# Modulation pages ahead of both layers' first projection product, and three small moves at the two ends of a hybrid decoder step

**Profile.** How to read it: one execution, slowest core, us unless ns; L and a number is a source line. 1 busy time by engine, 2 the same in 40 slices (tenths; PEclk the granted TensorE clock), 3 DMA queues, 4 the chain that set the end, 5 groups by cost and what they waited for, 6 DMA issues and landing times.

```text
span 1592.7 us, 38054 instructions
## 1 busy us (share of the span) xinstructions
PE 1556.1 (98%) x17094; PEld 975.9 (61%) x17094; DVE 529.0 (33%) x1244; ACT 190.8 (12%) x524; POOL 69.8 (4%) x118
## 2 busy tenths in 40 slices
PE   7999999999999999999999999999999999999997
PEld 3887798999998877944444444444444444445554
DVE  4568267656556672741101101110111011101133
ACT  3123213111112232131000000000000000000000
POOL 1115000000000110010000000000000000000010
PEclk9999999999999999999999999999999999999999
DMA  9998979786359754579999999999999999999995
GB/s 361 358 368 262 302 265 333 262 273 213 128 173 332 243 176 153 174 300 373 413 409 394 417 418 402 418 415 405 418 404 414 417 404 418 416 403 418 409 390 194
DMA packets 174360, 535.43 MB, mean 336 GB/s; under 512 B 12535, under 2 KB 101413, under 8 KB 161394
## 3 DMA queue, kind: packets, MB, share of 16 engines
q1 hardware_dynamic: 158274, 494.58, 81.2%
q0 software_dynamic: 8784, 29.03, 5.5%
q10 hardware_dynamic: 7136, 9.34, 1.8%
HBM read 517.53 MB, written 15.82 MB: 335 GB/s over the span
## 4 chain that ended last, share of the span: by engine, by line
PE 92%; DMA 4%; DVE 3%; ACT 1%; issue 1%; SPq 0%; ACTq 0%; DVEq 0%
PE banks L2107 35%; PE banks L1294 19%; PE banks L2128 17%; PE banks L1651 7%; DMA ring<-in_w_exp_up 3%; PE banks L1570 2%; PE banks L1959 2%; PE banks L1942 2%; PE banks L1786 1%; PE banks L1326 1%; PE banks L1729 1%; DMA ring<-in_w_ada 1%; ACT hT L952 0%; PE banks L1700 0%; PE banks L1496 0%
## 5 line engine op out<-in xcount | busy, mean ns | idle before, releaser
L2107 PE MATMUL banks<-ring,area 128*32 128x448 f32 x3072 | 301.8, 539 | 1.5 <-DMA ring<-in_w_exp_up 0.8
L2107 PE MATMUL banks<-ring,xT 128*32 128x448 f32 x3072 | 301.5, 539 | 1.3 <-DMA ring<-in_w_exp_up 1.3
L631 DVE TENSOR_TENSOR area<-banks,area 128x448 f32<-128x448 f32 x48 | 45.8, 954 | 572.4 <-ACT area L1252 572.4
L2128 PE MATMUL banks<-area 128*32 128x256 f32 x3840 | 226.2, 379 | 1.8 <-issue 1.8
L2107 PEld LDWEIGHTS banks<-ring,xT 128*32 128x32 f32 x3072 | 106.0, 110 | 164.4 <-issue 154.6
L2107 PEld LDWEIGHTS banks<-ring,area 128*32 128x32 f32 x3072 | 100.9, 110 | 171.1 <-issue 162.0
L2128 PEld LDWEIGHTS banks<-area 128*32 128x32 f32 x3840 | 129.3, 110 | 110.0 <-issue 46.4
L1651 PE MATMUL banks<-hT,ring 128*128 128x264 f32 x512 | 119.6, 387 | 0.0
L1252 ACT ACTIVATE area<-banks 128x448 f32<-128x448 f32 x48 | 26.1, 545 | 774.7 <-PE banks L2107 774.7
L1651 PEld LDWEIGHTS banks<-hT,ring 128*128 128x128 f32 x512 | 95.4, 190 | 17.2 <-ACT area L1072 1.3
L2128 PE MATMUL banks<-ring,area 128*32 128x256 f32 x1536 | 89.3, 379 | 0.7 <-DVE area L639 0.6
(11 more groups left out here) (375 smaller groups left out, 1322.9 us busy)
## 6 DMA issues: line engine op xcount, KB each, us to landing
ring<-in_w_exp_gate SPq DMA_DIRECT2D x128, 896.0 KB, 13.7
ring<-in_w_exp_up SPq DMA_DIRECT2D x128, 896.0 KB, 15.8
area<-in_w_exp_down SPq DMA_DIRECT2D x62, 1024.0 KB, 15.0
ring<-in_w_ada SPq DMA_DIRECT2D x96, 512.0 KB, 9.0
ring<-in_w_in SPq DMA_DIRECT2D x32, 1024.0 KB, 13.0
ring<-in_w_exp_down SPq DMA_DIRECT2D x32, 1024.0 KB
area<-in_w_exp_down SPq DMA_DIRECT2D x31, 512.0 KB
ring<-in_w_ff_gate SPq DMA_DIRECT2D x11, 1024.0 KB, 8.8
```

The lines of the kernel that those rows point to most:

```text
L631: dve.tensor_tensor(F["act_tok"][:, t, :].rearrange("p (i n) -> p n i", i=BODY), bank[3 + t][:, 0:SLICE].rearrange("p (n i) -> p n i", i=B ...
L2107: mm = pe.matmul(bank[t + 3 * half][32 * g:32 * g + 32, 0:SLICE], tokens[:, t, 32 * r:32 * r + 32], w[half][:, SLICE * g:SLICE * (g + 1)], ...
L2128: mm = pe.matmul(bank[6 + t // 2][32 * q:32 * q + 32, (t % 2) * S:(t % 2 + 1) * S], FFN["actT"][:, m % 2, t, 32 * i:32 * i + 32], wide(at) ...
```

**Old kernel.**

| | before |
|---|---|
| time, median of 3 runs | 1600.09 us (1595.65 to 1601.2) |
| the profiled execution's own time | 1594.39 us |
| its span | 1592.7 us |
| TensorE busy, share of the span | 1556.1 us, 98% |
| VectorE, ScalarE, GpSimd busy | 33%, 12%, 4% |
| DMA moved, mean rate | 535.43 MB, 336 GB/s |

**Computes.**

```python
mod = jax.nn.silu(c) @ w_ada_l + b_ada_l              # c: 1 prompt row and 8 sample rows; w_ada_l: 1024 x 6144
sh1, sc1, gt1, sh2, sc2, gt2 = jnp.split(mod, 6, axis=-1)
h = rms_norm(x, g_mix_l) * (1 + sc1) + sh1
q, k, v, u, g = in_proj(h, w_in_l, ...)               # 1024 x 4096
x = x + gt1 * (merged_branches(q, k, v, u, g) @ w_out_l)
h2 = rms_norm(x, g_ffn_l) * (1 + sc2) + sh2
f = swiglu(h2, ...) if layer == 0 else moe_swiglu(h2, ...)   # dense 1024 x 2816, then top 2 of 8 experts of 3584
x = x + gt2 * f
```

**Modification.**

1. Layer 0's pages 16 to 19 stand ahead of the first pair of w_in, in the list and on TensorE, where they wait until VectorE has read pages 0 to 15 out of the bank (`mod_out`). `later_ada` spreads the other twelve: none, two, two, two, four, two.
2. Layer 1's pages 24 to 31 leave the feed-forward of layer 0 and stand ahead of layer 1's first pair, behind pages 32 to 39. VectorE reads them in `early_mod`, with one transpose and one addition more there; the read in the feed-forward covers eight pages instead of sixteen.
3. The DMA of the samples' rows of `c` is the first of ScalarE's queue instead of the third of SP's.
4. Each of the six last gathers waits for the one before it, and `add_picked` stands behind the sixteen turns instead of inside the last expert's.
5. The samples' output is made in two halves over two banks each, instead of four quarters.

```diff
-        LATER_ADA = (16, 18, 20, 22, 24, 28, 32)
+        LATER_ADA = (20, 20, 22, 24, 26, 30, 32)
...
-            return range(14 + 2 * i, 16 + 2 * i) if 1 <= i <= 8 else range(0)
+            return range(14 + 2 * i, 16 + 2 * i) if 1 <= i <= 4 else range(0)
...
-                for n in range(16):
+                for n in range(20):
                     yield ada_page(l, n)
             else:
-                for n in range(32, 40):
+                for n in itertools.chain(range(32, 40), range(24, 32)):
                     yield ada_page(l, n)
...
-                    if b == 0 and e == E - 1:
-                        dve.wait_ge(s.y_got, 16 * 6)
-                        dve.wait_ge(s.gate_tok_out, 5)
-                        for i in range(3):
-                            add_picked(i)
+                dve.wait_ge(s.y_got, 16 * 6)
+                dve.wait_ge(s.gate_tok_out, 5)
+                for i in range(3):
+                    add_picked(i)
                 dve.wait_ge(s.d_used, BODY * TURNS)
...
-                for q in range(4):
-                    n = slice(S * q, S * q + S)
-                    dve.wait_ge(s.y_mm, 3)
-                    base(dve.tensor_tensor(y_out[0:NS, 2, n], bank[(6, 7, 3, 4)[q]][0:NS, 0:S], gate_tok_s[:, n], ALU.mult))
-                    dve.tensor_tensor(y_out[0:NS, 2, n], y_out[0:NS, 2, n], x_tok_s[:, n], ALU.add).then_inc(s.final_out, 1)
+                dve.wait_ge(s.y_mm, 3)
+                for half, b in ((0, 6), (1, 3)):
+                    n = slice(512 * half, 512 * half + 512)
+                    base(dve.tensor_tensor(y_out[0:NS, 2, n].rearrange("p (a n) -> p a n", a=2), banks[0:NS, b:b + 2, 0:S],
+                                           gate_tok_s[:, n].rearrange("p (a n) -> p a n", a=2), ALU.mult))
+                    dve.tensor_tensor(y_out[0:NS, 2, n], y_out[0:NS, 2, n], x_tok_s[:, n], ALU.add).then_inc(s.final_out, 2)
...
-            sp.dma_start(PRO["c_tok"][1:NC, :], A["c_sample"]).then_inc(s.c_in, 16)
...
                 for j in range(2):
+                    if i or j:
+                        pool.wait_ge(s.y_got, 16 * (2 * i + j))
                     pool.indirect_dma_start(picked[j][i], None, y_rows,
...
         def _(act):
+            act.dma_start(PRO["c_tok"][1:NC, :], A["c_sample"]).then_inc(s.c_in, 16)
             act.dma_start(PRO["x_tok"], A["x_prompt"][0].rearrange("(i p) d -> p i d", p=P)).then_inc(s.tokens_in, 16)
...
+            pe.wait_ge(s.mod_out, 1)
+            for n in range(16, 20):
+                modulation(0, n, 0)
...
-                    for n in range(34, 40):
+                    for n in itertools.chain(range(34, 40), range(24, 32)):
                         modulation(1, n, 0)
...
-                        read_mod(1, 6, 16, 31, w_sum[:, 3072:3584]).then_inc(s.mod_out, 1)
+                        read_mod(1, 6, 16, 23, w_sum[:, 3072:3072 + S], 8).then_inc(s.mod_out, 1)
...
                     if l:
+                        step(read_mod(l, 0, 24, 31, mod_spare[:, S:2 * S], 8))
                         read_mod(l, 0, 32, 39, mod_spare[:, 0:S], 8).then_inc(s.mod_out, 1)
```

More of the change, by code:

```diff
@@ L9 @@
 from contextlib import ExitStack
+import itertools
 import numpy as np
```

**Outcome.** The kernel now needs 0.52% more time.

The changed kernel takes 1605.42 us, median of nine runs (1602.5 to 1608.89); the kernel before, in nine runs on the same chip, 1596.86 us. The ratio is 1.0052, 95% interval 1.0041 to 1.0063: some 8.3 us slower. The forecast was 1607.6 us and slower. The profiled execution took 1608.89 us, the longest of the nine, so its trace shows 14.4 us more than the profiled execution of before, and not all of that is in the middle of the runs.

The account below looks back on a forecast made before the run. TensorE's work bounds the kernel, with holes of 2.0 and 1.7 us ahead of the layers' first products. Terms +1.5 - 3.9 + 10.2 + 1.7 - 1.5 - 0.5 = +7.5 us gave 1607.6 us, range 1604 to 1612.

Parts of the forecast that it names:

- the gathers' -1.5: Kernel's end: gathers one by one relieve the expert pages, -1.5 us (0 to -3.1); additions end 1.4 us before L649.
- Layer 0, forecast +1.5: Layer 0's first product: four pages delay its weight pair to 37.9 us, start 3.5 later, 2.0 saved later: +1.5 us.
- the slow stretch: Behind a TensorE idle hole: lower clock lengthens the first product; unchanged in layer 0, +1.7 us expected in layer 1.
- Feed-forward, -3.9: Layer 0's feed-forward: loses layer 1's eight pages from between its pairs, 0.86 + 3.00 = -3.9 us.
- Layer 1, +10.2 and +1.7: Layer 1's first product: pair lands at 491.8 us, start 10.2 us later, then 1.7 us more from a slow clock.
- The ring: Ahead of layer 1: slots free only at 475.5 us, so four pages and the pair wait; pair lands at 487.2.
- The collision: Ahead of layer 1: GpSimd's key pages share the DMA engines with SP's, moving the pair from 487.2 to 491.8 us.
- a sign that the prediction itself had named: Kernel's end: the prediction is wrong if VectorE's additions of the gathered rows end behind the last product.
- rival C: Kernel's end: the chain of gathers is late, landing at 1572 us; +15.6 us, 1615.7 us; chance 0.10.
- The samples' end, -0.5: Samples' output: eight instructions taking 3.1 us become four taking 2.6, -0.5 us (0 to -0.6).
- Rival A: Both layers' first products: pages late, but little; about +0.5 us, 1600.6 us, no change; chance 0.28.
- rival B: Both layers' first products: pages fill the holes as the pairs land in time; -8.7 us, 1591.4 us; chance 0.12.

Follow-up runs that it names:

- run 6: Kernel before, with only four pages (28 to 31) instead of eight moved in front of layer 1's first product: ratio 0.9988, -1.9 us.
- run 7: Kernel before, with layer 1's eight pages moved and GpSimd's loads of layer 1 held until the first weight pair has landed: ratio 1.0015, +2.4 us.
- run 2: Kernel before, with only layer 1's eight pages moved out of the feed-forward to ahead of layer 1's first product: ratio 1.0040, +6.4 us.
- run 11: Kernel before, with four layer 1 pages moved, GpSimd's loads held, the two-bank samples' end and the gathers one by one: ratio 0.9983, 1594.25 us.
- run 4: Changed kernel with the gathers and their additions put back as they were: 1605.51 us, ratio 1.0050 to the kernel before.
- run 12: Changed kernel measured once more, unchanged: 1604.88 us, ratio 1.0064 to the kernel before.
- run 8: Kernel before, with four pages ahead of layer 1's first product and GpSimd's loads held until the first weight pair has landed: ratio 0.9981, 1593.86 us.
- run 1: Kernel before, with only layer 0's four pages put in front of its first product: ratio 1.0003.
- run 3: Kernel before, with only the gathers one by one and their additions behind the last turn: ratio 0.9995.
- run 5: Kernel before, with only the c rows at the head of ScalarE's queue and the samples' end by two banks: ratio 1.0006.

**Why the prediction was right, and where it was not.**

The total came within 1 us of the forecast's +7.5, and part of that is luck: layer 0 and the feed-forward were each some 0.6 us below their terms, and the gathers' -1.5 did not come. The step that carries the sum, layer 1, was right.

**Layer 0, forecast +1.5.** Right in mechanism. The pair landed at 37.8 (asked for at 21.2, 16.6 us on the way), for 37.9 forecast, and the hole and the slow stretch stayed. It came to 0.6 to 1.2 us in the four traces with these pages, against the trace of before: from the start of the first product to layer 0's branch product the kernel saved 2.6 us and not the 2.0 of the sum (143.86 instead of 146.43). The size is not settled, as the branch product starts between 180.5 and 182.3 us in nine traces without the pages, run 6's without the slow stretch left out.

**Feed-forward, -3.9.** Mis-sized: -4.45. The sum took the matmuls of the pages alone; the instructions behind each group of pages were also 0.2 us longer (1.10 instead of 0.90 us), for three pairs. The chain of waits before, from 335 to 385 us, has both kinds:

```profile
341.43 1.10 PE banks L1326 x8
...
347.93 0.90 PE banks L1326 x8
```


**Layer 1, +10.2 and +1.7.** Right, and both of its causes were taken apart. The ring: with four pages, which leave none to be asked for behind layer 0's last product, the wait is gone (run 6); it was 4.7 us (run 7), for 487.2 less 481.57, 5.6. The collision: forecast 491.8 less 487.2, 4.6 us; holding GpSimd's loads gave 5.0 (run 7). The product starts 11.2 us later by the trace of the change, 9.7 in run 2. The slow stretch cost 1.5 and 2.3 us, for 1.7.
The Trainium skill's page "DMA: Bandwidth & Descriptors", section Queues, rings and completion order, says that a DMA engine takes turns between the queues with work, a whole packet at a time. The trace agrees: 459 packets of the one queue and 486 of the other in six microseconds, and 1.50 MB against 0.78, so the queue with the smaller packets got the fewer bytes.

**The gathers, -1.5, with the additions "hidden by 1.4 us".** This is the step that failed, by a sign that the prediction itself had named. In the changed kernel the additions were not hidden: they ended 5.65 and 1.67 us behind the last product. The forecast gave the chain 46.9 us from the first issue to the last landing (1517.1 to 1564); it took 47.0 alone, 49.1 in run 11, and 48.0 and 52.6 in the changed kernel, up to 10.4 us for a large gather. And the forecast set that landing against an L649 that stood at 1580.8, 63.7 us behind the first issue; in the changed kernel the last product ended 62.3 and 61.7 us behind it, as the expert products before it were shorter: 881.8 and 881.9 us, 1.2 less than in the trace of before and 3.1 less than in run 4, the same kernel with the old gathers. What they gain there, the chain's lateness takes: from the start of the expert products to the end it is 896.6 us in run 4 and 896.7 in run 12, and the times do not differ (1605.51 and 1604.88 us). So of the term's -1.5 nothing was left in the middle of the runs. Half of its reason held: the down products' idle on "issue" is 0.7 to 1.8 us in all ten traces with the old gathers and absent in all four with the chain. The other half did not: the idle for expert pages, 2.2 us in the trace of before and up to 4.6 in the others with the old gathers, is 3.6 to 6.8 in those four. In the first trace the lateness and the lower clock behind it (the granted clock was 0.62 from 1592 to 1600 us, and the scatter took 5.73 us instead of 4.28) made up the +6.5 at the end: rival C's mechanism, in a run that was 3.5 us above the median.
The Trainium skill, "DMA: Bandwidth & Descriptors", Rules for kernel authors, speaks for issuing early and waiting late. The traces agree: six gathers asked for at once were in VectorE's hands 22.2 us after the first issue, six in turn 47 to 53 us after it.

**The samples' end, -0.5.** -0.35 by the trace, too small for the times. **The c rows, 0.** SP's first page went out 0.34 us earlier, as forecast; the tokens were turned 0.9 us later, of which nothing is told at the first product, and in the changed kernel that waits for its pair.

**Rival A** fell with layer 1's wait, and **rival B** fell because the pages and the pair stood in one queue; in layer 1 the hole that B wanted filled is filled with half the pages (run 8).

**Open.** The ratios of runs 1, 2, 3 and 5 add up to +4.4 thousandths, the changed kernel shows 5.2 and 6.4; the intervals overlap, and whether the parts add up was not settled; the expert products alone differ by up to 3.8 us among traces whose edits leave them as they are. Nor was it why the expert products became shorter with the chain in the changed kernel (881.8 and 881.9 us from their start to the last down product) and not in runs 3 and 11 (886.0 and 885.4, within the 883.1 to 886.9 of the ten traces without it).

**What to carry to other kernels.**

Filling a hole of an engine with work that brings its own data only helps when that data doesn't stand in front of what ended the hole: count the ring's slots back from the weights that the next product needs, and move only so much as was asked for before the pause. Then look which other queue starts at the same moment, as the queue with the larger packets took 1.50 of 2.28 MB here; one wait on the landing of the urgent transfer was enough here. A chain of transfers that must end before a product needs slack for both ends: here the same six gathers took 47.0 to 52.6 us, and the product came 61.7 to 67.3 us behind the first of them.

**What the runs showed of the hardware.**

- The slow stretch behind layer 0's hole comes in thirteen of the fourteen traces; in run 6's it doesn't: the product took 7.36 us with the same 2.0 us hole, and the clock stayed at 1.00 in that stretch. It is not a sure consequence of the hole.

```profile
32.00:40.00 8.00, 5.96 (x27) 4.67 (x27) 7.16 (x18) 5.18 (x13) 1.11 (x3) 1.00 1.05 379
```

- A gather of 128 rows, alone in its queue but beside the expert pages, took 8.5 to 10.4 us from its issue to the next one's in the four traces that have the chain.
